# Transfers of 4 MB from the first gate group on, and another form for the last quarter of the output

## What was changed

Transfers of four units begin at unit 132 instead of 192, in three sets of the same 12 slots; the fourth set joins at unit 192, as before. The last eight units come as 2, 2, 1, 1, 1 MB and four pieces of 256 KB. The activations `x_t` come in two transfers instead of four, from rows padded by 1 KB in HBM, and `cols` is issued by SyncE ahead of the stream instead of by ScalarE. The last quarter of the output is kept token-major: the last unit is multiplied into another bank, where the two halves of the partitions hold two halves of the columns; the sum of the group's other ten units is added by matmuls with `dup`; gate and residual are turned to that form beforehand (`end_turn`), and two VectorE operations on 128x256 end the work. The host puts the output together accordingly.

```diff
--- before.py
+++ after.py
@@ -99,7 +99,7 @@
 AT = {u: n for n, u in enumerate(UNITS)}
 
 
-SWITCH = 192
+SWITCH, GROWTH = 132, 192
 
 
 def ring(count):
@@ -107,13 +107,12 @@
 
     slots, uses, landings = [], [None] * count, {}
     wait_for, holder = [], {}
-    n, order = 0, [12, 0, 4, 8]
+    n, order = 0, [0, 4, 8]
     while n < count:
-        size = 2 if n < SWITCH else 4
-        if n < SWITCH:
-            slot = n % RAW_RING
-        else:
-            slot = order[(n - SWITCH) // 4 % 4]
+        size = 2 if n < SWITCH else 4 if n < count - 8 else 2 if n < count - 4 else 1
+        if n == GROWTH:
+            order = [RAW_RING] + order
+        slot = n % RAW_RING if n < SWITCH else order[0] + n % 4
         wait_for.append((n, size, slot, [holder[slot + e] for e in range(size) if slot + e in holder]))
         landings[slot] = landings.get(slot, 0) + 1
         for e in range(size):
@@ -121,6 +120,8 @@
             slots.append(slot + e)
             uses[n + e] = (slot, landings[slot])
         n += size
+        if n > SWITCH and n % 4 == 0:
+            order = order[1:] + order[:1]
     return slots, uses, wait_for
 
 
@@ -158,6 +159,12 @@
 
 assert len(UNITS) % IN_ROW == 0 and SWITCH % RAW_RING == 0 and SWITCH % IN_ROW == 0
 RAW_SLOT, LANDING, TRANSFERS = ring(len(UNITS))
+
+
+LAST_G = f"fo{OG - 1}"
+END_BANK, TURN_BANK = 2, 3
+HALF = UN // 2
+END_TURN_W = FIRST[LAST_G] + 3
 
 
 COLS = {}
@@ -285,6 +292,7 @@
         h2 = next_at("h2", KD * OWN)
         r2 = next_at("r2", OWN)
         yf = next_at("yf", UK * OWN)
+        end_gate, end_x2 = h2[:, 0:HALF], h2[:, HALF:UN]
         silu_g = next_at("silu_g", UK * OWN)
         st_u = next_at("st_u", FG * UK * OWN)
 
@@ -295,9 +303,8 @@
         cols_landed, core_landed, wf_landed, att_landed, xo_kept = (
             sem(n) for n in ("cols_landed", "core_landed", "wf_landed", "att_landed", "xo_kept"))
         last_landed = [sem(f"last_landed{i}") for i in range(UK)]
-        x_landed = [sem(f"x_landed{i}") for i in range(KD // UK)]
-        raw_landed = {i: sem(f"raw_landed{i}") for i in range(0, RAW_RING + MORE_RAW, 2)}
-        last_unit_landed = sem("last_unit_landed")
+        x_landed = [sem(f"x_landed{i}") for i in range(KD // HB)]
+        raw_landed = [sem(f"raw_landed{i}") for i in range(RAW_RING + MORE_RAW)]
         out_landed = sem("out_landed")
         pool_set, pool_late = sem("pool_set"), sem("pool_late")
         cact_done, x_squared, x_summed, x_rooted, xr_ready = (
@@ -324,6 +331,7 @@
         x2_done, x2a_done, x2_squared, x2_summed, x2_rooted, h2_scaled, h2_ready = (
             sem(n) for n in ("x2_done", "x2a_done", "x2_squared", "x2_summed", "x2_rooted", "h2_scaled", "h2_ready"))
         u_ready, y_done = sem("u_ready"), sem("y_done")
+        end_turned, end_kept, end_scaled = sem("end_turned"), sem("end_kept"), sem("end_scaled")
         dve_step = sem("dve_step")
 
         def by_k(t, n=OWN):
@@ -345,9 +353,10 @@
 
         @block.sync
         def _(sp):
+            sp.dma_start(cols[:], cols_in).then_inc(cols_landed, 16)
             for m, (n, size, slot, before) in enumerate(TRANSFERS):
                 row, o = n // IN_ROW, n % IN_ROW * UNIT
-                if n == SWITCH:
+                if n == GROWTH:
 
                     sp.wait_ge(p_out, PAIRS)
                 for used, j in [UNITS[u] for u in before]:
@@ -362,20 +371,17 @@
                     sp.dma_start(slots(slot, size), stream_in[row, :, o:o + size * UNIT]).then_inc(raw_landed[slot], 16)
                 else:
 
-                    sp.dma_start(slots(slot, 2), stream_in[row, :, 0:2 * UNIT]).then_inc(raw_landed[slot], 16)
-                    sp.dma_start(slots(slot + 2, 1), stream_in[row, :, 2 * UNIT:3 * UNIT]).then_inc(last_unit_landed, 16)
                     for j in range(UK):
-                        at_ = slice(3 * UNIT + j * UN, 3 * UNIT + (j + 1) * UN)
-                        sp.dma_start(cut(raw[slot + 3], j, UN), stream_in[row, :, at_]).then_inc(last_landed[j], 16)
+                        at_ = slice(o + j * UN, o + (j + 1) * UN)
+                        sp.dma_start(cut(raw[slot], j, UN), stream_in[row, :, at_]).then_inc(last_landed[j], 16)
                 if m < 2:
-                    for q in (2 * m, 2 * m + 1):
-                        sp.dma_start(hid[:, q * UK * S:(q + 1) * UK * S], x_t[:, q * UK * S:(q + 1) * UK * S]
-                                     ).then_inc(x_landed[q], 16)
+                    at_ = slice(m * HB * S, (m + 1) * HB * S)
+                    sp.dma_start(hid[:, at_], x_t[:, at_]).then_inc(x_landed[m], 16)
                 if m == 2:
                     sp.dma_start(core[:], core_in).then_inc(core_landed, 16)
                     sp.dma_start(wf[:], wf_in).then_inc(wf_landed, 16)
             for g in range(OG):
-                sp.wait_ge(y_done, UK * (g + 1))
+                sp.wait_ge(y_done, UK * (g + 1) if g < OG - 1 else UK * g + 1)
                 o = slice(g * UK * OWN, (g + 1) * UK * OWN)
                 sp.dma_start(out[:, o], result[:, o]).then_inc(out_landed, 16)
             sp.wait_ge(out_landed, 16 * OG)
@@ -439,9 +445,6 @@
             mm = nc.tensor.matmul
 
             def landed(n):
-                if n == len(UNITS) - 2:
-                    pe.wait_ge(last_unit_landed, 16)
-                    return
                 sem_, count = LANDING[n]
                 pe.wait_ge(raw_landed[sem_], 16 * count)
 
@@ -547,6 +550,37 @@
                 for b in range(TB):
                     last = nc.tensor.transpose(bank[4 + h % 2][:, b * P:(b + 1) * P], cut(k_rows[b], hh, DH), ident)
                 last.then_inc(k_turned, 1)
+
+            def end_unit(slot, r):
+
+                e = bank[END_BANK]
+                for j in range(UK):
+                    k = DFF // P - UK + j
+                    pe.wait_ge(last_landed[j], 16)
+                    for half in range(2):
+                        last = mm(e[half * OWN:(half + 1) * OWN, 0:HALF], lhsT=cut(st_u, k, OWN),
+                                  rhs=raw[slot][:, j * UN + half * HALF:j * UN + (half + 1) * HALF], start=j == 0,
+                                  stop=j == UK - 1)
+                    if j == 1:
+
+                        pe.wait_ge(evicted, r + 1)
+                        for half in range(2):
+                            mm(e[half * OWN:(half + 1) * OWN, 0:HALF], lhsT=dup,
+                               rhs=rows[r % 2][:, half * HALF:(half + 1) * HALF], start=False, stop=False)
+                last.then_inc(unit_done, 1)
+
+            def end_turn():
+
+                b = bank[TURN_BANK]
+                for half in range(2):
+                    rows_ = slice(half * OWN, (half + 1) * OWN)
+                    for i in range(HALF // P):
+                        k = KD - UK + half * (HALF // P) + i
+                        mm(b[rows_, i * P:(i + 1) * P], lhsT=mod_col(5, k).to_broadcast([P, OWN]), rhs=ident, start=True,
+                           stop=True)
+                        last = mm(b[rows_, HALF + i * P:HALF + (i + 1) * P], lhsT=cut(x2, k, OWN), rhs=ident, start=True,
+                                  stop=True)
+                last.then_inc(end_turned, 1)
 
             def row_unit(w):
                 name = GROUP_OF[w]
@@ -585,13 +619,15 @@
                 slot = RAW_SLOT[AT["w", w]]
                 if w < NW - 1:
                     landed(AT["w", w])
+                if w == NW - 1:
+                    end_unit(slot, r)
+                    return
+                ks = n * UK - (UK if name == LAST_G else 0)
                 for j in range(UK):
                     k = q * UK + j
-                    if w == NW - 1:
-                        pe.wait_ge(last_landed[j], 16)
 
                     o = acc_bank[k % 2 * OWN:(k % 2 + 1) * OWN, :]
-                    last = mm(o, lhsT=cut(st, k, OWN), rhs=cut(raw[slot], j, UN), start=k < 2, stop=k >= n * UK - 2)
+                    last = mm(o, lhsT=cut(st, k, OWN), rhs=cut(raw[slot], j, UN), start=k < 2, stop=k >= ks - 2)
                 last.then_inc(unit_done, 1)
 
             def flip(name):
@@ -649,7 +685,11 @@
                     if w == FLIP_Q[r]:
                         flip(Q_GROUPS[r])
                 for name in ending(w, FLIP):
-                    flip(name)
+                    if name != LAST_G:
+                        flip(name)
+                if w == END_TURN_W:
+                    pe.wait_ge(x2_done, KD)
+                    end_turn()
                 if w == KVA_E + 4:
 
                     pe.wait_ge(ka_normed, 1)
@@ -754,11 +794,10 @@
         def _(act):
             do = nc.scalar.activation
 
-            act.dma_start(cols[:], cols_in).then_inc(cols_landed, 16)
             act.wait_ge(cols_landed, 16)
             do(cact[:], param("c"), ACT.Silu).then_inc(cact_done, 1)
             for k in range(KD):
-                act.wait_ge(x_landed[k // UK], 16)
+                act.wait_ge(x_landed[k // HB], 16)
```

(28 more changed lines are left out.)

## The computation

```python
mod = c_act @ w_ada[l] + b_ada[l]                      # 2048 x 12288
h = rms_norm(x, norm1_w[l]) * (1.0 + scale1) + shift1
proj = h @ w_in[l]                                     # q, k, v of two branches, f_logit, two gates
...
y_a = swa_sink_attention(q_a, k_a, v_a, swa_sinks[l]) @ w_o_swa[l]
...
y_f = forgetting_attention(q_f, k_f, v_f, log_f) @ w_o_fox[l]
merged = jax.nn.sigmoid(g_a) * y_a + jax.nn.sigmoid(g_f) * y_f
x = x + gate1 * (merged @ w_out[l])
h2 = rms_norm(x, norm2_w[l]) * (1.0 + scale2) + shift2
g, u = jnp.split(h2 @ w_ffn_in[l], 2, axis=-1)         # 2048 x 11264
x = x + gate2 * ((jax.nn.silu(g) * u) @ w_ffn_out[l])  # 5632 x 2048
```

## Where the time went without the edit

| | |
|---|---|
| time of the kernel, median of 3 runs | 1050.4 us (1049.4 to 1051.98) |
| time of the profiled execution | 1058.52 us |
| its span, slowest core (core 3) | 1056.7 us |
| spans of the eight cores | 1049.0 to 1056.7 us |
| PE busy | 865.1 us (82%) |
| DVE busy | 212.4 us (20%) |
| ACT busy | 119.5 us (11%) |
| read from HBM by this core | 349.10 MB, mean 331 GB/s |
| chain that ended last, by engine | DMA 62%, PE 36% |

### One profiled run, no edit

How to read it: one execution, slowest core, us unless ns; L and a number is a source line. 1 busy time by engine, 2 the same in 40 slices (tenths; PEclk the granted TensorE clock), 3 DMA queues, 4 the chain that set the end, 5 groups by cost and what they waited for, 6 DMA issues and landing times.

```text
span 1056.7 us, 9312 instructions; the slowest of 8 cores (1049.0 to 1056.7 us)
## 1 busy us (share of the span) xinstructions
PE 865.1 (82%) x3362; PEld 359.7 (34%) x3362; DVE 212.4 (20%) x279; ACT 119.5 (11%) x259; POOL 32.0 (3%) x28
## 2 busy tenths in 40 slices
PE   2767979798789699999999977987777777668766
PEld 0222333444344254444444333332232222223222
DVE  0220062774674554012110102000000000000000
ACT  1301022001300000112131100100000000000000
POOL 0000000101000000030000000000000000000000
PEclk9857989898899899999998776879889898997889
DMA  9999999999999999999999999999999999999994
GB/s 268 332 332 332 334 328 334 331 339 340 334 338 333 342 339 341 343 332 337 341 336 341 336 342 336 343 339 345 337 341 338 340 344 341 339 342 337 343 335 152
DMA packets 21210, 350.22 MB, mean 331 GB/s; under 512 B 2352, under 2 KB 3248, under 8 KB 3888
## 3 DMA queue, kind: packets, MB, share of 16 engines
q1 hardware_dynamic: 20880, 348.96, 97.9%
q10 hardware_dynamic: 288, 0.67, 0.2%
HBM read 349.10 MB, written 0.52 MB: 331 GB/s over the span
## 4 chain that ended last, share of the span: by engine, by line
DMA 62%; PE 36%; issue 1%; DVE 0%; SPq 0%; ACT 0%; DVEq 0%; ACTq 0%
DMA more_raw<-stream 34%; DMA first_raw<-stream 27%; PE bank L594 16%; PE bank L491 13%; PE bank L613 2%; PE bank L519 1%; PE bank L454 1%; PE bank L468 1%; PE bank L738 1%; DVE acc L959 0%; PE bank L719 0%; PE bank L720 0%; PE bank L721 0%; SPq L362 0%; PE bank L619 0%
## 5 line engine op out<-in xcount | busy, mean ns | idle before, releaser
L491 PE MATMUL bank<-first_raw,hid 128*128 128x512 f32 x544 | 255.6, 628 | 43.9 <-DMA first_raw<-stream 40.4
L594 PE MATMUL bank<-first_raw,st_h 128*64 128x512 f32 x928 | 234.5, 652 | 43.6 <-DMA first_raw<-stream 41.0
L491 PEld LDWEIGHTS bank<-first_raw,hid 128*128 128x128 f32 x544 | 107.5, 202 | 180.1 <-issue 180.1
L959 DVE SCALAR_TENSOR_TENSOR acc<-first_raw,cact,acc 128x1024 f32<-128x1024 f32 x112 | 138.0, 1287 | 87.6 <-DMA first_raw<-stream 87.6
L594 PEld LDWEIGHTS bank<-first_raw,st_h 128*64 128x64 f32 x928 | 70.6, 148 | 179.4 <-issue 177.6
L594 PE MATMUL bank<-first_raw,st_u 128*64 128x512 f32 x256 | 64.4, 657 | 20.8 <-DMA first_raw<-stream 20.8
L804 ACT ACTIVATE rows<-bank 128x512 f32<-128x512 f32 x50 | 29.8, 596 | 413.8 <-PE bank L594 413.8
L468 PE MATMUL bank<-first_raw,cact 128*32 128x512 f32 x256 | 42.3, 789 | 36.7 <-DMA first_raw<-stream 21.8
L613 PEld LDWEIGHTS bank<-core,rows 128*128 128x128 f32 x400 | 52.1, 203 | 44.9 <-issue 44.9
L613 PE MATMUL bank<-core,rows 128*128 128x64 f32 x400 | 58.5, 293 | 2.0 <-ACT rows L804 2.0
L1131 DVE TENSOR_TENSOR st_u<-bank,silu_g 128x256 f32<-128x256 f32 x11 | 4.7, 425 | 266.8 <-PE bank L613 266.8
(11 more groups left out here) (152 smaller groups left out, 353.1 us busy)
## 6 DMA issues: line engine op xcount, KB each, us to landing
first_raw<-stream SPq DMA_DIRECT2D x97, 2048.0 KB, 29.1
first_raw<-stream SPq DMA_DIRECT2D x24, 4096.0 KB, 40.1
more_raw<-stream SPq DMA_DIRECT2D x9, 4096.0 KB, 40.3
hid<-x_t SPq DMA_DIRECT2D x4, 1024.0 KB, 21.4
first_raw<-stream SPq DMA_DIRECT2D x1, 1024.0 KB, 37.6
first_raw<-stream SPq DMA_DIRECT2D x4, 256.0 KB, 37.8
att<-att ACTq DMA_DIRECT2D x1, 576.0 KB, 13.1
out<-result SPq DMA_DIRECT2D x4, 128.0 KB, 23.8
```

Source lines behind the costliest of these rows:

```text
L491: return mm(o, lhsT=cut(hid, k)[:, toks], rhs=cut(raw[RAW_SLOT[AT["w", w]]], j, UN), start=k == 0, stop=k == KD - 1)
L594: last = mm(o, lhsT=cut(st, k, OWN), rhs=cut(raw[slot], j, UN), start=k < 2, stop=k >= n * UK - 2)
L959: v.scalar_tensor_tensor(out=dst, in0=src, scalar=c, in1=dst, op0=ALU.mult, op1=ALU.add).then_inc(ada_mac, 1)
```

## On the chip

Change in run time: +0.33%.

| | before | after |
|---|---|---|
| time, median | 1050.3 us | 1054.23 us |
| ratio, after to before | | 1.0033 (95% interval 1.0021 to 1.0046) |
| time of the profiled execution | 1058.52 us | 1053.5 us |
| span, slowest core | 1056.7 us (core 3) | 1051.3 us (core 7) |
| spans of the eight cores | 1049.0 to 1056.7 us | 1038.8 to 1051.3 us |

The change made the kernel 0.33% slower, some 4 us. The forecast was 1043.5 us and a gain. The one profiled execution of before was a long one; that of after was an ordinary one, so the two spans must not be subtracted.

The account below looks back on a forecast made before the run. Transfers were taken to set the pace, 350 MB at about 338 GB/s. End 6 less 0.7, middle 0.5 and start 1 made 7 us less: 1043.5 us, with 1040 to 1047.5 in 8 cases of 10.

Parts of the forecast that it names:

- the middle: Larger transfers from unit 132 on: 1.3 us gained by faster transfers, against a gap of 0 to 2 us; net gain 0.5 us.
- this moment: Transfer issued at 432.3 us, after the last unit of keys and values: about 2.3 us queued, gap of 0 to 2 us.
- The gain of the middle: Slices 16 to 22: 4 MB transfers at 340.4 GB/s instead of 338.0 with 2 MB, 0.7% of 185 us, 1.3 us.
- The end: After the last landing: TensorE ends about 1 us later, shorter closing work; 6 us less, 0.7 us taken back.
- The other half: Closing work after TensorE: two VectorE operations of about 0.5 us each replace 3.0 us of copy, flip and residual.
- The start: First slice: padded rows and fewer transfers of the activations may give 1 us.
- The other side: Queue dry about 1 us at each of 15 new sets, low clock halving the end's gain: about 1061 us; slower 0.04.

## Review

### Why the prediction was wrong

It forecast 1043.5 us, 7 us less than before. Measured were 1054.23 us, a ratio of 1.0033 (1.0021 to 1.0046).

**Main cause.** A transfer of four units is issued only when all four units that it overwrites have been used, so up to two units, 6.2 us of transfer time, are queued later than with transfers of two. In this kernel that reserve is needed around 430 us, when TensorE comes out of the keys and values with nearly the whole ring unused behind it, and it is missing where TensorE's clock was low just before. With the release held back alone, and transfers of the old size, the kernel became 4.3 us slower (ratio 1.0040, 1.0023 to 1.0057); with the larger transfers alone its ratio was 1.0060 (1.0033 to 1.0088). These two lost 4.3 and some 6 us, on other chips. The changed kernel lost 3.5 us, with a new end that by its trace gains 3.6; so up to 3 us of its loss are not accounted for. In the trace of the changed kernel the DMA engines of the slowest core stood still for 8.8 us between 428 and 440 us while TensorE was busy all the time. This kernel is bound by its transfers, and most of such time shows in its end: with the release held back, the cores ended 3.7 us later on average, against a mean of some 5 us for which their DMA engines stood still.

**The step that failed: the middle.** The prediction saw this moment. It took the transfer that waits for the last unit of keys and values, found only 2.3 us queued without the pair ahead of it, and allowed a gap of 0 to 2 us, against a gain of 1.3 us. The mechanism was right and its size was not. The reserve was read from one core of one execution, whose granted clock was 1.00 from 400 to 440 us. On the changed kernel's slowest core the clock was 0.81 from 400 to 428 us, and the work of two units of keys and values took 32.8 us instead of 27.7; the gap was 8.8 us there and 3.5 us or more on every core. For the clock at which the reserve was read, the gap was sized rightly: with the larger transfers alone, two cores at 1.00 in 400 to 450 us stood still for 0 to 0.5 us, while six at 0.77 to 0.79, in the same execution, stood still for 13.5 to 18 us. With transfers of 2 MB on the same chip, cores at that low clock stood still for 5.5 to 11 us. The kernel's time is that of the slowest of eight cores, so it is the core with the lowest clock in this stage that has to be reckoned with: in that execution one at 0.81 in 300 to 430 us ended at 1060.0 us, and one at 0.93 at 1040.7 us. A smaller term was missing too: after the issue into the empty queue 2.2 us passed before a byte moved, nearly all of the 2.3 us of reserve.

**The gain of the middle did not come.** It was taken as 0.7% from slices of 2 MB and of 4 MB transfers at different places of one trace. At the same place, 430 to 530 us, with half of the matmuls of keys and values left out so that no core's queue was dry, the eight cores moved 338 to 339 GB/s with 2 MB and 338 to 340 with 4 MB on the same chip, means of 338.5 and 339.1: 0.2%. With both kernels whole, on another execution of each, the two cores of the changed kernel whose queue never ran dry moved 339 GB/s there, and those of the kernel before 336 to 338, so a small gain is not excluded.

**The end was over-sized.** TensorE was to end 1 us after the last landing and ended 3.5 us after it. The set of 4 MB ahead of the fine transfers landed at 1020.7 us, and from there TensorE was busy without a break to 1048.1 us: it was still catching up with that set, at a clock of 0.63 in the first 4 us and of 0.91 on average after them, when the last pieces came. The other half was right: the two VectorE operations took 0.44 and 0.42 us, and with their waits 1.04 us instead of 3.0. From the last landing to the end passed 6.7 us instead of 10.3, so 3.6 us were gained of 5.3; over the eight cores it was 5.6 to 7.3 us instead of 7.2 to 12.9. In time even less is seen: the changed kernel with 4 MB transfers only from unit 192 on, as before, had a ratio of 0.9996 (0.9971 to 1.002). Averaged over its cores, that kernel ended 1.1 us earlier than the one before. Why more of the gain is not seen in the time stays open; the spread of the slowest core on that chip, several microseconds from run to run, is larger than it.

**The start gave nothing.** 1 us was forecast for padded rows and fewer transfers. Alone it had a ratio of 1.000 (0.9962 to 1.0038).

**The other side, as it was named.** The prediction's strongest way to a slower kernel was three sets running dry at each of the 15 new sets, with 1061 us. The kernel did get slower by dry queues, in its own trace mainly at one place. That three sets can be too few in the attention stage itself was right as well, for cores at the low clock. With half of the matmuls of keys and values left out, the stretch from 430 to 470 us stayed at 335 to 342 GB/s on all cores even with the larger sets, but in 530 to 600 us four cores fell to 304 to 319 GB/s, all of them at 0.81 in that stretch or in the 60 us before it; the other four, at 0.95 or more in both, moved 340 or 341. There four units with their attention matmuls take 16.3 us at 0.81, against about 12.4 us for their transfer. With transfers of 2 MB no core of that kernel fell under 337 GB/s there, and its median was 5.3 us lower.

**What is not the cause.** The changed kernel's trace has a lower clock and a dry moment near 160 us, which the first trace of the kernel before has not. With both kernels on one chip the clock in 100 to 160 us was 0.89 to 0.97 in either, and the dip near 160 us appeared with the old start as well as with the new one, on cores at 0.78. It goes with the clock of an execution. Whether the first comparison had such a difference by chance in its traces alone, or in most of its runs, stays open. On that common chip the changed kernel's ratio was 0.9975 (0.992 to 1.0031), so the loss of 0.33% is what the first chip gave, not a constant.

### What to carry to other kernels

A larger transfer into a ring costs reserve even where its bandwidth is equal: the ring is released in the same grains. Before enlarging, look for a place where issue to landing is short (here 14.7 us, against a median of 29.1 for the transfers of 2 MB), subtract what the coarser release holds back and what passes before the first byte moves (2.2 us here), and do it with the lowest clock that any core shows, not with that of the core in the trace. To make use of fine last transfers, the transfers ahead of them have to be fine early enough for TensorE to have caught up.

### What the runs showed of the hardware

The granted clock of a stretch was often 0.81, between the level of 1.2 GHz (0.5) and that of 2.4 GHz (1.00), for tens of microseconds (0.81 from 400 to 428 us), on some cores of a chip and not on others, and it differed between executions of one kernel. The Trainium skill, "TensorE: Matmul & The Clock Gate", section "Seeing it yourself", names a limiter that takes the whole die to 13/16 of the clock, 81.2%, when three or more of its cores run dense matmuls. The level agrees with the rows at 0.81. That it takes the whole die does not: with the larger transfers alone, cores 0 and 1 were at 0.81 in 420 to 430 us while cores 2 and 3 of the same die were at 1.00, all four with TensorE busy. The chips differed by 2%: the kernel before took 1042 us on one and 1064 us on another.

Less work for TensorE went with a lower clock: with half of the matmuls of keys and values left out, the mean clock over all cores and runs was 0.82, against 0.88 for the kernel before on that chip, and the kernel gained only 0.4% (ratio 0.9961, 0.9926 to 0.9996). A core moved mostly 335 to 350 GB/s wherever its queue was not empty, with 2 MB as with 4 MB transfers. From issue into an empty queue to the first byte passed 2.2 us (436.8 to 439.0 us). The Trainium skill, "HBM Reference", section "Specifications (TRN2)", gives about 358 GB/s as the share of a core when both cores of a pair stream; the measured 340 lies 5% below it.
